# Whole fp32 matmuls of 64 tokens on alternating column halves, in place of split weights, from the B projection on

## The chip, the cores and the metric

The kernel runs on all 8 cores of one Trainium2 chip, the same program on each. Each core owns 64 of the 512 tokens; it computes what depends on all tokens itself and needs nothing from the other cores. The metric is device time in microseconds of the slowest core, the median of several runs. The cores are counted in two dies (0 to 3 and 4 to 7).

## The reference

One decoder layer on x of 512 tokens by 2048 channels, everything in float32:

```python
xn = rms_norm(h, pre_mix_g)
mix = hybrid_mixer(xn, ...)                # below
h = h + rms_norm(mix, post_mix_g)
ff = swiglu(rms_norm(h, pre_ffn_g), w_gate, w_up, w_down)
h = h + rms_norm(ff, post_ffn_g)

# hybrid_mixer
proj = xn @ w_in                           # 2048 x 10800
ya = (norm(hgrn2(...)) * a_norm_g * silu(ga)) @ w_proj_a     # 1024 x 2048
yb = nsa(...) @ w_proj_b                                     # 1024 x 2048
merged = sigmoid(merge_a) * ya + sigmoid(merge_b) * yb
return merged @ w_out                                        # 2048 x 2048
# swiglu: silu(h @ w_gate) * (h @ w_up) @ w_down, D_FF = 5632
```

The change concerns the matmuls with w_proj_b, w_proj_a, w_out, w_gate, w_up and w_down. Only the core's own 64 tokens go through them.

## The kernel before, in words

**Weights.** All weights come as one stream of 504 units. A unit is 128 partitions of 1024 floats, 512 KB: two contraction blocks of 128 rows by 512 output columns. `STREAM` is the order, `AT[name, q]` the place of unit q of block `name`. The first part (units 0 to 175) works on all 512 tokens in rounds C, F0, F1, K, V, I0, I1, with the core's own blocks (qa, sg, qb, ma, mb) between. The late part is 328 units: pb0 to pb3 (B projection, 4 units each), pa0 to pa3 (A projection, 4 each), o0 to o3 (8 each), g0, u0, g1, u1 ... g10, u10 (8 each), d0 to d3 (22 each). Every core reads every unit.

**Slots.** SyncE issues one transfer for each unit in stream order (`load`, L412, L420) into a ring of 4 KB-per-partition slots. It first waits until the unit that used the slot, or the tile that lay there, has been read. 8 slots exist from the start; 23 more become free while I0 and I1 end (the token tiles x_hi, x_lo and own_x_parts, and some others). So up to 31 units are on their way or waiting in the late part; 30 from g0 on, where one slot is taken out.

**The split.** TensorE multiplies rounded fp32 (fp32r) in one pass instead of several. To keep precision a unit is split: ScalarE copies it rounded into one of four w_hi tiles (`split_hi`, L1004), VectorE writes the rest, raw minus w_hi, over the raw slot as w_lo (`split_lo`, L1341). The two engines run the split three units ahead. The token side is split too: in the late part a tile holds the rounded 64 tokens in columns 0 to 63 and their rests in columns 64 to 127 (`hi_part` L1125, `lo_part` L1350). `own_tokens` (L872) then issues for each block of 128 rows one matmul with w_hi and one with w_lo, 128 columns wide, and rows 0 to 63 and 64 to 127 of the result in PSUM are added later. From I1 on every eighth unit is direct (`DIRECT`, L113): no split, one fp32 matmul for each block from the raw slot. The trace shows such a matmul as two records. All matmuls of this kind have line L498, the helper `mm`.

**After a block.** A block of 512 output columns ends in one bank of PSUM. ScalarE (VectorE for u) copies it to SBUF (own_out, up_out), and TensorE turns it to feature order and adds the two 64-row halves in one go with a matrix of two stacked identities (`turn_late`, `turn_gate`, `turn_up`; line L498 with consts,own_out or consts,up_out), or just adds the halves (`sum_out`, `sum_down`). These side matmuls stand at unit 2 of a later block in TensorE's order. There are 2 norms over 2048 channels in the late part, before g0 and after d3, and the square sums of a third within g0.

**Order.** It is written by hand: each engine runs through `STREAM` and calls its `side` at each unit. On TensorE and ScalarE and VectorE the side work stands in program order with the units.

**Column halves elsewhere.** `weigh_values` (L552) has fp32 matmuls with 64 stationary columns whose output goes to PSUM partitions 0 to 63 for one head and 64 to 127 for the next, first all of one head, then all of the other. For even steps the first of each head has only 32 rows.

Of the kernel before, what the change touches and what calls it, by code (L numbers as in the profile page):

```python
# [56 lines left out]
RAW_MORE = 23  # L57
Z_AT = 129.8125
DIRECT_EVERY = 8
# [52 lines left out]
FIRST_LATE = AT["I1", 7] + 1  # L112
DIRECT = [u >= FIRST_LATE and (u - FIRST_LATE) % DIRECT_EVERY == 2 for u in range(len(STREAM))]  # L113
# [47 lines left out]
def hybrid_block(nc, w, x_t, x_own, w_gate, vecs, consts, mask, rope_k, pe, w2, b2, g_post, g_postf, out):  # L161
    with ExitStack() as ctx:
# [9 lines left out]
        slot_at = [4 * (SPLIT_RING + r) for r in range(RAW_BASE)] + [48 + 4 * r for r in range(18)] + [121, Z_AT + 44, Z_AT + 48, Z_AT + 68, Z_AT + 74]  # L172
# [52 lines left out]
        def z(name, shape, dt, kb):  # L225
# [48 lines left out]
        OAS = z("oa_parts", [P, HEADS, P], F32R, 52)  # L274
# [14 lines left out]
        OBS = z("ob_parts", [P, PAIRS, P], F32R, 56)  # L289
# [14 lines left out]
        HF = z("hidden", [P, 2, 4 * OWN], F32, 42)  # L304
# [12 lines left out]
        hi_ready, lo_ready, unit_done, bank_done = sem("hi_ready"), sem("lo_ready"), sem("unit_done"), sem("bank_done")  # L317
        vec_in, con_in, cmp_in, kcs_in = (sem(n) for n in ("vec_in", "con_in", "cmp_in", "kcs_in"))
# [24 lines left out]
        ob_hi, ob_lo, st_done, st_ready, it_ready, ro_done, osq_ready, omean_done, ostd_ready, oa_ready, oa_hi, oa_lo = (  # L343
            sem(n) for n in ("ob_hi_ready", "ob_lo_ready", "st_done", "st_ready", "it_ready", "ro_done", "osq_ready",
                             "omean_done", "ostd_ready", "oa_ready", "oa_hi_ready", "oa_lo_ready"))
        late_out, late_turned, late_taken, m_ready, m_hi, m_lo = (sem(n) for n in (
            "late_out", "late_turned", "late_taken", "m_ready", "m_hi_ready", "m_lo_ready"))
        gp_in, gpf_in, gain_spread, gain_ready = sem("gp_and_x_in"), sem("gpf_in"), sem("gain_spread"), sem("gain_ready")
        o_out, o_summed, o_sq, o_gained, tot_ready, nstd_ready, h_ready, ht_done, hg_ready, h_hi, h_lo, rh_half, rh_ready = (
            sem(n) for n in ("o_out", "o_summed", "o_sq", "o_gained", "tot_ready", "nstd_ready", "h_ready", "ht_done",  # L350
                             "hg_ready", "h_hi_ready", "h_lo_ready", "rh_half", "rh_ready"))
        gate_out, up_out, gate_turned, up_turned, silu_done, hid_ready, hid_hi, hid_lo = (sem(n) for n in (
            "gate_out", "up_out", "gate_turned", "up_turned", "silu_done", "hid_ready", "hid_hi_ready", "hid_lo_ready"))
# [12 lines left out]
        for reader, slots in ((LAST_OWN_X, (16, 17)), (LAST_SCORE, (18, 19, 20, 21)), (LAST_VALUE, (22,))):  # L366
            freed[AT[reader]] = [RAW_BASE + r for r in slots] + freed.get(AT[reader], [])
        freed_by = {r: reader for reader, slots in freed.items() for r in slots}
        added = 0
        for u in range(len(STREAM)):  # L370
# [4 lines left out]

            if u == AT["g0", 0]:
                ring.remove(RAW_BASE + 21)
# [8 lines left out]
        def wait_split(engine, u):  # L386

            engine.wait_ge(lo_ready, SPLIT_NO[u] + 1)

# [21 lines left out]
        def _(sp):  # L411
            def load(u):  # L412
                r = slot_of[u]
                if before[u] is not None:

                    sp.wait_ge(unit_done, before[u] + 1)
                elif r >= RAW_BASE:

                    sp.wait_ge(unit_done, freed_by[r] + 1)
# [76 lines left out]
        def _(pe_):  # L496
# [282 lines left out]
            def spread_gain(n):  # L779
# [5 lines left out]
                else:  # L785

                    pe_.wait_ge(h_lo, 4)
# [84 lines left out]
            def own_tokens(u, name, q, parts, bank, last_q):  # L872
                side(name, q, 0)
                if DIRECT[u]:
                    pe_.wait_ge(landed[slot_of[u]], 16 * use_of[u])
                else:
                    wait_split(pe_, u)
                for j in range(2):
# [3 lines left out]
                    if DIRECT[u]:  # L882
# [28 lines left out]
            for u, (name, q) in enumerate(STREAM):  # L911
                if name in ROUND_NAMES:
                    all_tokens(u, name, q)
                elif name in OWN_BLOCKS:
# [10 lines left out]
                    if name == "pb0" and q == 0:  # L925
                        pe_.wait_ge(ob_lo, 1)
# [943 lines left out]
```

## Time and profile before

| | us |
|---|---|
| median of 3 runs | 1041.52 |
| lowest, highest run | 1040.31, 1057.74 |
| profiled execution: span of the slowest core (4) | 1046.8 |
| spans of all cores in it | 1023.0 to 1046.8 |
| TensorE matmul busy, slowest core | 983.1 (94%) |
| VectorE busy | 724.7 (69%) |
| ScalarE busy | 607.9 (58%) |
| read from HBM per core | 270.84 MB |

The span is measured from a core's first to its last instruction; the device time also holds what lies around it. Of the profiled execution the page gives the span alone. Busy shares are averages over the whole span. The DMA share is the mean busy share of the core's 16 DMA engines in a window, and a value near 1 means that all of them are busy throughout. PEclk is the granted TensorE clock, 1.00 being 2.4 GHz.

### The profile page before, as it was taken

What the parts mean: (1) busy time and instruction counts of PE and PEld (TensorE: products, weight loads), DVE (VectorE), ACT (ScalarE), POOL (GpSimd) and SP (SyncE); (2) the same over time, 40 slices, a digit from 0 to 9 for tenths busy, and PEclk for the clock granted to TensorE, in tenths of its full rate; (3) what the DMA queues carried; (4) which work ended last, traced back from release to release, by engine and by line L of the source; (5) the groups of instructions that cost most, each with busy time, mean ns of one, the idle gap of its engine ahead of it and who ended that gap; (6) DMA issues with size and microseconds to landing.
All of it is one profiled execution on the core that took longest, in us unless ns stands there. A gap on an engine that the chain in (4) does not pass through costs nothing.

```text
span 1046.8 us, 11982 instructions; the slowest of 8 cores (1023.0 to 1046.8 us)
## 1 busy us (share of the span) xinstructions
PE 983.1 (94%) x4417; PEld 732.8 (70%) x4425; DVE 724.7 (69%) x847; ACT 607.9 (58%) x743; POOL 42.8 (4%) x53
## 2 busy tenths in 40 slices
PE   8999999999999999999999999899999888878785
PEld 6888888888877867778888756565766556644442
DVE  5868546577878765454454988796898677766675
ACT  4745444565555554444445776786777666665564
POOL 5500000000000000000000000000000000000000
PEclk9888888999999999999998999998999898999999
DMA  8857556676668875337999999999999999999994
GB/s 268 265 152 218 164 169 181 188 220 197 181 201 242 264 215 146 120 121 255 317 330 330 332 324 340 321 335 330 325 337 323 340 329 332 334 329 336 322 340 147
DMA packets 77706, 275.30 MB, mean 263 GB/s; under 512 B 8896, under 2 KB 8944, under 8 KB 77584
## 3 DMA queue, kind: packets, MB, share of 16 engines
q1 hardware_dynamic: 75648, 270.18, 81.1%
q0 software_dynamic: 2000, 4.36, 1.7%
q8 instruction: 35, 0.57, 0.2%
q14 instruction: 23, 0.19, 0.1%
HBM read 270.84 MB, written 0.52 MB: 259 GB/s over the span
## 4 chain that ended last, share of the span: by engine, by line
PE 64%; DMA 21%; DVE 8%; ACT 4%; issue 2%; SPq 1%; DVEq 0%; ACTq 0%
PE ps L498 62%; DMA w_raw<-in_w 21%; DVE w_lo L1341 7%; ACT w_hi L1004 3%; PE ps L547 1%; SPq L420 1%; DVE up_out L1711 0%; PE ps L606 0%; DVEq L1334 0%; SPq L425 0%; DVE y L1761 0%; DVE hidden_parts L1350 0%; DVE negmax L1452 0%; ACT junk L1116 0%; DVE gated_b L1667 0%
## 5 line engine op out<-in xcount | busy, mean ns | idle before, releaser
L1341 DVE TENSOR_TENSOR w_lo<-w_raw,w_hi 128x1024 fp32r<-128x1024 f32 x463 | 554.9, 1230 | 243.4 <-ACT w_hi L1004 240.2
L1004 ACT ACTIVATE w_hi<-w_raw 128x1024 fp32r<-128x1024 f32 x463 | 474.0, 1053 | 322.9 <-PE ps L498 238.6
L498 PE MATMUL ps<-w_hi,h_parts 128*128 128x512 f32 x308 | 140.3, 455 | 6.4 <-DVE w_lo L1341 5.9
L498 PE MATMUL ps<-w_lo,h_parts 128*128 128x512 f32 x308 | 126.5, 411 | 0.0
L498 PE MATMUL ps<-x_hi,w_hi 128*128 128x512 f32 x256 | 107.2, 423 | 3.6 <-ACT w_hi L1004 3.2
L498 PE MATMUL ps<-x_hi,w_lo 128*128 128x512 f32 x256 | 105.1, 415 | 0.0
L498 PE MATMUL ps<-x_lo,w_hi 128*128 128x512 f32 x256 | 104.8, 414 | 0.0
L498 PE MATMUL ps<-w_hi,hidden_parts 128*128 128x512 f32 x154 | 69.4, 450 | 22.8 <-DVE w_lo L1341 21.8
L498 PEld LDWEIGHTS ps<-w_hi,h_parts 128*128 128x128 f32 x308 | 61.4, 199 | 40.8 <-DVE w_lo L1341 23.8
L498 PE MATMUL ps<-w_hi,own_x_parts 128*128 128x512 f32 x224 | 89.2, 398 | 0.0
L498 PE MATMUL ps<-w_lo,own_x_parts 128*128 128x512 f32 x224 | 89.0, 397 | 0.0
L498 PE MATMUL ps<-w_hi,x_hi 128*128 128x512 f32 x192 | 79.6, 414 | 0.0
L498 PE MATMUL ps<-w_hi,x_lo 128*128 128x512 f32 x192 | 75.1, 391 | 0.0
L498 PE MATMUL ps<-w_lo,x_hi 128*128 128x512 f32 x192 | 75.0, 391 | 0.0
L498 PEld LDWEIGHTS ps<-w_lo,h_parts 128*128 128x128 f32 x308 | 61.3, 199 | 16.0 <-issue 4.6
L498 PEld LDWEIGHTS ps<-w_hi,hidden_parts 128*128 128x128 f32 x154 | 29.4, 191 | 57.2 <-DVE w_lo L1341 47.2
L498 PEld LDWEIGHTS ps<-x_hi,w_hi 128*128 128x128 f32 x256 | 52.4, 205 | 14.7 <-ACT w_hi L1004 3.4
L498 PE MATMUL ps<-w_lo,hidden_parts 128*128 128x512 f32 x154 | 61.7, 401 | 0.0
L498 PEld LDWEIGHTS ps<-x_hi,w_lo 128*128 128x128 f32 x256 | 52.6, 206 | 10.9
L498 PEld LDWEIGHTS ps<-x_lo,w_hi 128*128 128x128 f32 x256 | 52.4, 205 | 9.8
L498 PEld LDWEIGHTS ps<-w_hi,own_x_parts 128*128 128x128 f32 x224 | 43.3, 193 | 9.7 <-DVE w_lo L1341 0.2
L498 PEld LDWEIGHTS ps<-w_lo,own_x_parts 128*128 128x128 f32 x224 | 43.3, 193 | 8.6
(318 smaller groups left out, 1134.8 us busy)
## 6 DMA issues: line engine op xcount, KB each, us to landing
w_raw<-in_w SPq DMA_DIRECT2D x504, 512.0 KB, 13.5
x_in<-in_x_t SPq DMA_DIRECT2D x8, 512.0 KB, 12.8
cmp_in_k<-cmp_in_k POOLq DMA_DIRECT2D x2, 256.0 KB, 6.4
cmp_in_v<-cmp_in_v POOLq DMA_DIRECT2D x2, 256.0 KB, 8.6
rope_k<-in_rope_k POOLq DMA_DIRECT2D x1, 512.0 KB, 7.3
keys_hi_over_lo<-keys_hi POOLq DMA_DIRECT2D x4, 128.0 KB, 4.4
keys_hi_over_lo<-keys POOLq DMA_DIRECT2D x4, 128.0 KB, 6.7
keys_lo_over_hi<-keys POOLq DMA_DIRECT2D x4, 128.0 KB, 5.0
```

The source lines that it names most:

```text
L420: sp.dma_start(raw[r][:], w[u]).then_inc(landed[r], 16)
L498: return nc.tensor.matmul(o, l, r, start=start, stop=stop, skip_group_check=True)
L547: o = nc.tensor.transpose(ps[:, 5, c * P:(c + 1) * P], PB[k % 3][:, c * P:(c + 1) * P], ident)
L1004: act_fn(whi[n % SPLIT_RING][:], raw[r][:], ACT.Copy).then_inc(hi_ready, 1)
L1341: tt(low[r][:], raw[r][:], whi[p][:].bitcast(F32), SUB).then_inc(lo_ready, 1)
```

## The change

- `DIRECT` is true for each unit from pb0 on. Nothing is split there, and the two units before pb0 belong to the first part.
- The late tiles hold 64 columns of whole fp32 tokens instead of 128 of parts: `OBF` and `OAF` are used as they are, `MS`, `XF`, `HS` keep their places at half the size. All calls of `hi_part` and of the late `lo_part`, and their counters, go. Matmuls wait for the value itself (`o_ready`, `oa_ready`, `m_ready`, `hg_ready`, `hid_ready`).
- The new `own_whole` issues for each unit two fp32 matmuls with 64 stationary columns: block 0 into PSUM partitions 0 to 63, block 1 into 64 to 127 of the same bank. The side work that added hi and lo rows adds even and odd blocks as it stands.
- Each half has its own counter: the last even matmul raises `even_done`, the odd one `unit_done`. `wait_unit` waits for both.
- Four more slots, where the w_hi ring was (0, 4, 8 and 12 KB), are free after the last own block mb3; and the slot that was taken out at g0 stays. By the code's own rule this gives 35 slots; loads 204 to 210 are the first that get one sooner.

```diff
-RAW_MORE = 23
+RAW_MORE = 27
-FIRST_LATE = AT["I1", 7] + 1
-DIRECT = [u >= FIRST_LATE and (u - FIRST_LATE) % DIRECT_EVERY == 2 for u in range(len(STREAM))]
+FIRST_LATE = AT["pb0", 0]
+DIRECT = [u >= FIRST_LATE for u in range(len(STREAM))]
...
-        MF = z("merged", [P, 2, 4, OWN], F32, 16)
-        MS = z("merged_parts", [P, DT, P], F32R, 20)
+        MS = z("merged", [P, DT, OWN], F32, 20)
...
-        XF = z("h_parts", [P, DT, P], F32R, 64)
-        HGF = z("h_gained", [P, 2, 4, OWN], F32, 28)
-        HS = z("hidden_parts", [P, FT, P], F32R, 12)
+        XF = z("h_gained", [P, DT, OWN], F32, 64)
+        HS = z("hidden", [P, FT, OWN], F32, 12)
...
-        for reader, slots in ((LAST_OWN_X, (16, 17)), (LAST_SCORE, (18, 19, 20, 21)), (LAST_VALUE, (22,))):
+        for reader, slots in ((LAST_OWN_X, (16, 17)), (LAST_SCORE, (18, 19, 20, 21)), (LAST_VALUE, (22,)),
+                              (LAST_OWN_X, (23, 24, 25, 26))):
...
-            if u == AT["g0", 0]:
-                ring.remove(RAW_BASE + 21)
...
+        def wait_unit(engine, u):
+
+            engine.wait_ge(unit_done, u + 1)
+            if DIRECT[u]:
+                engine.wait_ge(even_done, u - FIRST_LATE + 1)
+
...
-                    sp.wait_ge(unit_done, before[u] + 1)
+                    wait_unit(sp, before[u])
...
-                    if DIRECT[u]:
-                        done = mm(ps[:, bank, :], parts[:, k, :].bitcast(F32), raw[slot_of[u]][:, ws], k == 0, end)
-                    else:
-                        hi_w, lo_w = whi[SPLIT_NO[u] % SPLIT_RING], low[slot_of[u]]
-                        mm(ps[:, bank, :], parts[:, k, :], hi_w[:, ws], k == 0, False)
-                        done = mm(ps[:, bank, :], parts[:, k, :], lo_w[:, ws], False, end)
+                    hi_w, lo_w = whi[SPLIT_NO[u] % SPLIT_RING], low[slot_of[u]]
+                    mm(ps[:, bank, :], parts[:, k, :], hi_w[:, ws], k == 0, False)
+                    done = mm(ps[:, bank, :], parts[:, k, :], lo_w[:, ws], False, end)
                 done.then_inc(unit_done, 1)
+
+            def own_whole(u, name, q, tokens, bank, last_q):
+
+                side(name, q, 0)
+                pe_.wait_ge(landed[slot_of[u]], 16 * use_of[u])
+                for j in range(2):
+                    done = mm(ps[OWN * j:OWN * (j + 1), bank, :], tokens[:, 2 * q + j, :],
+                              raw[slot_of[u]][:, j * T:(j + 1) * T], q == 0, q == last_q)
+                    done.then_inc((even_done, unit_done)[j], 1)
...
-                    own_tokens(u, name, q, OAS, n % 2, 3)
+                    own_whole(u, name, q, OAF, n % 2, 3)
...
-                    own_tokens(u, name, q, MS, 4 + j % 2, 7)
+                    if j == 0 and q % 2 == 0:
+                        pe_.wait_ge(m_ready, q // 2 + 1)
+                    own_whole(u, name, q, MS, 4 + j % 2, 7)
...
-                act.wait_ge(unit_done, AT[name, n_units(name) - 1] + 1)
+                wait_unit(act, AT[name, n_units(name) - 1])
...
                 if name == "g0" and 2 <= q <= 5:
                     c = q - 2
+                    act.wait_ge(h_ready, c + 1)
...
-                    lo_part(MS[:, 4 * j:4 * j + 4, OWN:P], MF[:, j % 2], MS[:, 4 * j:4 * j + 4, 0:OWN], m_hi, j + 1, m_lo)
+                    m = MS[:, 4 * j:4 * j + 4, :]
+                    tt(m, tiles4(ps[:, 2 + j % 2, 0:4 * OWN]), SM[:, 0, j], MUL).then_inc(late_taken, 1)
+                    then()
+                    tt(m, m, YB[:, j], ADD).then_inc(m_ready, 1)
...
-                    tt(HF[:, j % 2, :], SL[:, j % 2, :], ps[:, 6 + j % 2, 4 * OWN:8 * OWN], MUL).then_inc(hid_ready, 1)
-                if here == ("d0", 3) or (name[0] == "g" and name != "g0" and q == 3):
-                    j = int(name[1:]) - 1 if name[0] == "g" else FB - 1
-                    lo_part(HS[:, 4 * j:4 * j + 4, OWN:P], tiles4(HF[:, j % 2, :]), HS[:, 4 * j:4 * j + 4, 0:OWN], hid_hi, j + 1, hid_lo)
+                    tt(HS[:, 4 * j:4 * j + 4, :], tiles4(SL[:, j % 2, :]), tiles4(ps[:, 6 + j % 2, 4 * OWN:8 * OWN]), MUL).then_inc(hid_ready, 1)
```

## Rows read from the trace of the kernel before

**Rows 1.** Span and mean granted TensorE clock of core 3
```profile
core 3: 1030.3 us, clock 0.972
```
**Rows 2.** Windows: PE, PEld, DVE, ACT, POOL busy, PEclk, DMA share, GB/s; cores 4, 3
```profile
25.00:185.00 160.00, 159.05 (x696) 134.04 (x695) 106.95 (x138) 79.99 (x95) 19.69 (x19) 0.83 0.64 191
...
25.00:185.00 160.00, 158.90 (x785) 131.95 (x784) 120.45 (x152) 90.02 (x109) 18.60 (x18) 1.00 0.69 213
```
**Rows 3.** The page's chain that ended last, by line
```profile
PE ps L498 62%; DMA w_raw<-in_w 21%; DVE w_lo L1341 7%; ACT w_hi L1004 3%; PE ps L547 1%; SPq L420 1%; DVE up_out L1711 0%; PE ps L606 0%; DVEq L1334 0%; SPq L425 0%; DVE y L1761 0%; DVE hidden_parts L1350 0%; DVE negmax L1452 0%; ACT junk L1116 0%; DVE gated_b L1667 0%
```
**Rows 4.** Windows of core 3 from round I1 to the end
```profile
480.00:520.00 40.00, 40.00 (x181) 33.10 (x180) 20.50 (x20) 17.48 (x21) 0.00 (x0) 1.00 1.00 327
...
540.00:560.00 20.00, 20.00 (x82) 16.22 (x81) 9.15 (x14) 9.34 (x14) 1.00 (x2) 0.71 0.98 288
560.00:580.00 20.00, 20.00 (x96) 15.06 (x95) 19.02 (x21) 15.83 (x22) 0.00 (x0) 1.00 1.00 311
580.00:600.00 20.00, 19.67 (x66) 10.96 (x66) 16.23 (x20) 15.48 (x20) 0.49 (x1) 0.91 1.00 344
...
700.00:800.00 100.00, 98.32 (x398) 67.14 (x397) 85.70 (x84) 74.58 (x86) 0.00 (x0) 0.98 1.00 329
...
900.00:1000.00 100.00, 81.20 (x260) 43.91 (x258) 68.95 (x59) 60.67 (x64) 0.00 (x0) 1.00 1.00 332
...
545.00:1018.00 473.00, 427.34 (x1606) 282.54 (x1607) 363.79 (x356) 320.44 (x378) 0.49 (x1) 0.95 0.99 327
```
**Rows 5.** SyncE's waits (500 to 600 us), DMA issues (550 to 560, 900 to 910), core 3
```profile
SPq L420 <- PE ps L498: 76.0, 46, 8.8
...
w_raw<-in_w SPq DMA_DIRECT2D x7, 512.0 KB, 7.0
...
w_raw<-in_w SPq DMA_DIRECT2D x8, 512.0 KB, 18.7
```
**Rows 6.** The page's costliest groups: the split of the weights
```profile
L1341 DVE TENSOR_TENSOR w_lo<-w_raw,w_hi 128x1024 fp32r<-128x1024 f32 x463 | 554.9, 1230 | 243.4 <-ACT w_hi L1004 240.2
L1004 ACT ACTIVATE w_hi<-w_raw 128x1024 fp32r<-128x1024 f32 x463 | 474.0, 1053 | 322.9 <-PE ps L498 238.6
```
**Rows 7.** Timeline of TensorE, core 4: start, duration of the run of records
```profile
704.16 0.39 PE L498 MATMUL ps<-w_lo,h_parts 128*128 128x512 f32 x1
704.39 1.88 PE L498 MATMUL ps<-w_raw,h_parts 128*128 128x512 f32 x4
...
706.34 0.40 PE L498 MATMUL ps<-w_lo,h_parts 128*128 128x512 f32 x1
...
707.04 1.00 PE L498 MATMUL ps<-consts,own_out 128*128 128x64 f32 x8
707.85 0.48 PE L498 MATMUL ps<-w_hi,h_parts 128*128 128x512 f32 x1
```
**Rows 8.** Core 3, probabilities by values: timeline, its durations (ns min/median/max), then its windows
```profile
374.24 0.68 PE L498 MATMUL ps<-probs_t,values 128*64 128x64 f32 x8
...
380.12 0.97 PE L498 MATMUL ps<-probs_t,values 128*64 128x64 f32 x16
...
L498 PE MATMUL ps<-probs_t,values x16: 222/222/270, 380.1 to 380.9; 128*64 128x64 f32 x16
...
375.20:375.43 0.23, 0.23 (x5) 0.23 (x6) 0.00 (x0) 1.00 0.64 232
380.40:380.63 0.23, 0.23 (x10) 0.23 (x9) 0.00 (x0) 1.00 0.09 36
```
**Rows 9.** Groups of TensorE, core 3, 545 to 1021 us: turns of the late blocks
```profile
L498 PE MATMUL ps<-consts,own_out 128*128 128x64 f32 x147 | 19.7, 279 | 3.1 <-ACT own_out L1287 3.1
L498 PE MATMUL ps<-consts,up_out 128*128 128x64 f32 x88 | 15.1, 327 | 10.9 <-DVE up_out L1711 8.4 <-issue 2.5
```
**Rows 10.** Timeline of core 3 after the last landing
```profile
1017.90 1.06 ACT L1004 ACTIVATE w_hi<-w_raw 128x1024 fp32r<-128x1024 f32 x1 [0.16 <-DMA w_raw<-in_w]
...
1021.52 0.60 ACT L1309 ACTIVATE own_out<-ps 128x512 f32<-128x512 f32 x1 [2.55 <-PE ps L498]
```

More of the change, by code:

```diff
@@ L169, in at @@
             return nc.alloc_sbuf_tensor_at(name, shape, dt, offset=base + int(kb * KB))
-        slot_at = [4 * (SPLIT_RING + r) for r in range(RAW_BASE)] + [48 + 4 * r for r in range(18)] + [121, Z_AT + 44, Z_AT + 48, Z_AT + 68, Z_AT + 74]
+        slot_at = [4 * (SPLIT_RING + r) for r in range(RAW_BASE)] + [48 + 4 * r for r in range(18)] + [121, Z_AT + 44, Z_AT + 48, Z_AT + 68, Z_AT + 74, 0, 4, 8, 12]
         raw = [at(f"w_raw{r}", [P, UNIT], F32, kb) for r, kb in enumerate(slot_at)]
@@ L785, in spread_gain @@
                 else:
-                    pe_.wait_ge(h_lo, 4)
+                    pe_.wait_ge(hg_ready, 4)
                     pe_.wait_ge(gpf_in, 16)
@@ L924, in _ @@
                             pe_.wait_ge(own_taken, n)
-                    if name == "pb0" and q == 0:
-                        pe_.wait_ge(ob_lo, 1)
-                    own_tokens(u, name, q, OBS if name[:2] == "pb" else XO, OWN_BANK.get(name, 4), n_units(name) - 1)
+                    if name[:2] == "pb":
+                        if name == "pb0" and q == 0:
+                            pe_.wait_ge(o_ready, PAIRS)
+                        own_whole(u, name, q, OBF, OWN_BANK[name], 3)
+                    else:
+                        own_tokens(u, name, q, XO, 4, 7)
                 elif name in ("w1k", "w1v"):
@@ L966, in _ @@
                     if (name, q) == ("g0", 0):
-                        own_tokens(u, "first", q, XF, bank, 7)
+                        own_whole(u, "first", q, XF, bank, 7)
                     else:
-                        own_tokens(u, name, q, XF, bank, 7)
+                        own_whole(u, name, q, XF, bank, 7)
                 else:
@@ L1221, in side @@
                         act_fn(m, m, ACT.Sigmoid)
-                if here == ("I1", 3):
-                    hi_part(OBS[:, :, 0:OWN], OBF[:], o_ready, PAIRS, ob_hi)
                 if here in (("pb0", 0), ("pb0", 2)):
@@ L1243, in side @@
                     act_fn(ob[n % 2][:], ps[:, n % 2, :], ACT.Copy).then_inc(late_out, 1)
-                if q == 3 and (name in LATE[1:] or name == "o0"):
-                    j = LATE.index(name) - 1 if name != "o0" else 3
-                    act.wait_ge(m_ready, j + 1)
-                    act_fn(MS[:, 4 * j:4 * j + 4, 0:OWN], MF[:, j % 2], ACT.Copy).then_inc(m_hi, 1)
                 if (name, q, 0) in SPREAD_AT:
@@ L1267, in side @@
                     norm_root(0)
-                    for c in range(4):
-                        hi_part(XF[:, 4 * c:4 * c + 4, 0:OWN], HGF[:, c % 2], hg_ready, c + 1, h_hi)
                 if name == "g0" and 2 <= q <= 5:
                     c = q - 2
+                    act.wait_ge(h_ready, c + 1)
                     act_fn(junk[:], H[:, c * T:(c + 1) * T], ACT.Square, accum_out=ssq[:, 1, c:c + 1]).then_inc(rh_half, 1)
@@ L1641, in side @@
                         lo_part(v, v, KH[:], parts_hi, PARTS.index(what) + 1, parts_lo)
-                if here == ("I1", 3):
-                    lo_part(OBS[:, :, OWN:P], OBF[:], OBS[:, :, 0:OWN], ob_hi, 1, ob_lo)
                 if here in (("I0", 7), ("I1", 7)):
@@ L1661, in side @@
                     tt(OAF[:], OAF[:], tiles8(ps[:, 6, :]), MUL).then_inc(oa_ready, 1)
-                if here == ("pb3", 0):
-                    lo_part(OAS[:, :, OWN:P], OAF[:], OAS[:, :, 0:OWN], oa_hi, 1, oa_lo)
                 if here == ("pa1", 0):
```

79 lines of the change are left out of this document (23 added, 56 removed).

## The prediction, made before the changed kernel had run

> **What bounds the kernel now.** Read the cores first. Cores 4 and 5 are not typical: core 4 was granted 0.83 of the full TensorE clock from 25 to 185 us where core 3 had 1.00, and spans 1046.8 us, as the page has it, against 1030.3 [rows 1, 2]. That lies in a part that the change leaves alone, so the sum is made on core 3, the slowest of the other six. Around its span lie 1041.52 - 1030.3 = 11.2 us of the median (1057.74 - 1046.8 = 10.9 if the highest run is the profiled one).
>
> The page's chain names TensorE for 62% of the span and the weight DMA for 21% [rows 3]. That reads like a TensorE bound with the split behind it. The windows of core 3 say something else for the stage that is changed [rows 4]: the 16 DMA engines are busy 0.98 to 1.00 of the time in nearly every window from 480 us to 1010 us, moving 311 to 344 GB/s with one dip of 288, and 332 GB/s in the last long window. One unit is 512 KB, so it costs 524288 B / 332 GB/s = 1.58 us. From 900 to 1000 us TensorE even waits 19 us. The chain goes back through whichever instruction released the last one, but the SyncE waits [rows 5] only decide how many transfers are queued behind the one being served; where the share is 1.00 the transfers themselves are late, and the queue is deep (18.7 us from issue to landing, 12 units). So the stage ends when 328 units have come in, whoever reads them.
>
> **The change part by part.**
>
> *The split goes.* 287 of the 328 late units lose a ScalarE rounding and a VectorE subtraction: 287 x 1053 ns = 302 us and 287 x 1230 ns = 353 us [rows 6]. Both lie beside the DMA; they are worth nothing in the middle of the stage and something only after the last landing (below). The roundings and subtractions of ob, oa, merged, h and hidden go too; the longest chain they sat in, before g0, is covered by up to 31 prefetched units, 31 x 1.58 = 49 us.
>
> *TensorE per unit.* Split: four records 0.23 us apart, 0.93 us. Direct: four records from 704.39 to 706.11 (706.34 less one 0.23 step), 1.72 us, so 0.43 us each [rows 7]. After, every unit is direct with half the columns: records A1 A2 on the low half, B1 B2 on the high half, each still 512 columns long and so still 0.43 us. If B1 streams beside A2 and the next A1 beside B2, a unit costs 2 x 0.43 = 0.86 us; if not, 1.72 us. The kernel already has fp32 matmuls of 64 columns that go to the low half and then to the high half (probabilities by values). Eight on one half take 0.68 us with the last one's 0.22, so they start about 0.06 us apart. Where both halves follow each other without a matmul of another shape between, 16 take 0.97 us, less than 16 x 0.06 + 0.22 = 1.18, and across the change of half 10 are in flight in 0.23 us against 5 in a stretch of the same length on one half [rows 8]. So halves do overlap in fp32. The records are short, and how far 512-column ones overlap is not shown; I take 0.86 us, with 1.72 as the other bound.
>
> *Side work on TensorE.* It is not changed. Eight records of a turn take 0.81 us [rows 7], 0.10 each: 147 + 88 of them [rows 9] make 24 us, the rest of the stage's small matmuls about 10, idle steps 7. pb0 to pb3 took 37.3 us, of which 14 x 0.93 + 2 x 1.72 = 16.5 were units, so 21 us side chain. Together 62 us. Need after: 328 x 0.86 + 62 = 344 us, in the 493 us from pb0's first matmul (524.7) to the last landing (1017.9). TensorE is then late nowhere for long.
>
> *Transfers.* Bytes and order are the same. Up to unit 203 each load waits for the same reader as before. From unit 204 on four more slots (the old w_hi ring) are free after mb3, so a load may run 35 units ahead instead of 31. That matters only where the queue ran shallow: 288 GB/s from 540 to 560 us, with 7.0 us from issue to landing (about 4 units) instead of 18.7 [rows 4, 5]. Against 332 GB/s that lost 2.7 us; the window at 560 lost 1.3. Four more units are 6.3 us of work for the queue just there. Bounds: 0 (the loss is contention among cores) and 4.0 us; I take 3, since the short queue is what the dip and no later window share.
>
> *The tail.* The last unit lands about 1017.9; rounding, a subtraction that stands behind another, four matmuls, and the copy to own_out starts at 1021.52: 3.6 us [rows 10]. After: A1, then A2, then B2, 3 x 0.43 + 0.2 = 1.5 us (1.9 without overlap). Gain 2.1 us. What follows (sum of halves, norm, store) stays.
>
> *The added waits.* SyncE, ScalarE and VectorE wait for two counters instead of one. The odd half is issued last and ends last, so the second wait is met when the first is: nothing. ScalarE now waits for h_ready before the squares in g0; VectorE wrote h before anything of g0 could run, so nothing.
>
> *Rate.* Whether transfers go faster when ScalarE and VectorE leave SBUF alone: from 500 on the kernel has stretches with them at half load and at full load. 480 to 520 (VectorE 20.5 of 40 us busy) gave 327 GB/s, 700 to 800 (85.7 of 100) 329 [rows 4]. No gain taken. The Trainium skill, HBM Reference, section Specifications (TRN2), gives about 358 GB/s as one core's share when both cores of a pair stream. No window here holds that rate; by it the transfers from 524.7 on would take 493 x 327 / 358 = 450 us, an estimate of 43 us less, and the sum would be 993.
>
> **Sum.** 1041.5 - 2.1 - 3 = 1036.4 us: no change by the 2% (21 us) that a measurement of this kernel can tell. On core 3's span: 1030.3 to about 1025.
>
> **The rivals.**
>
> *A, slower: the halves take turns.* A unit costs 4 x 0.43 = 1.72 us. pb: 16 x 1.72 + 21 = 48.5 us, to 573; the other 312 units 537 us, side work and idle 41, to 1151; tail 1.9 less, so own_out near 1151.5 and the end 8.8 us later, 1160 + 11.2 = 1171 us. It decides from (493 - 62) / 328 = 1.31 us per unit; below that the DMA still hides it. For it: no 512-column pair is in the trace. Against it: rows 8. Chance 0.08.
>
> *B, slower: the clock.* Overlap is real, but gaps after each unit let the clock fall to its lower level (1.2 of 2.4 GHz), at which a unit costs 1.72 us. At three quarters of the stage at that level: 328 x 1.51 + 62 = 557 us, 64 more than there are, about 1100 us. It needs more than half of the stage at that level (average 1.31). Against it: from 900 to 1000 us TensorE worked 0.93 us in each 1.58 and was granted 1.00 [rows 4]; after it works 0.86 in each 1.58 and at the lower level it would be busy without a pause. Chance 0.03.
>
> *C, faster: the transfers gain.* Less traffic in SBUF, deeper queue all along. The best 20 us window gave 344 GB/s; held from 562 to 1017 that is 455 x (1 - 331 / 344) = 17 us: 1019 us, just past 2%. For it: the rate moves between 311 and 344 with no cause that the windows show. Against: 332 and 329 in the long ones, with VectorE 69% and 86% busy. Chance 0.07.
>
> The forecast has the remaining 0.82.
>
> **The numbers.** Predicted 1036.4. Its own range is 1031 (both gains at their bound, a fast run) to 1044. The range reaches down past C to 1010 and up to 1048 for a small loss in rate; A and B, 0.11, stay outside. Faster by over 2%: half of C and a little, 0.05. Slower: A and B, 0.11. Same: 0.84.
>
> **What would show it.** Right: DMA share 1.00 and 330 GB/s from 500 to 1010 us, chain through the weight DMA for about half the span, ScalarE and VectorE nearly idle after 600 us, TensorE waiting for landings; two w_raw records in each 0.43 us, on alternate halves; a shorter dip at 540 to 560 us; own_out 1.5 us after the last landing. Overlap wrong: four records 0.43 us apart one after the other, DMA share near 0.9. Clock wrong: overlap but 0.86 us steps and a low granted clock. The sum is wrong if the last landing moves by more than 5 us while the share stays 1.00: then the rate, which I hold fixed, was set by what the engines do.

## The result, and the profile after

The changed kernel took 1034.33 us (median of 4 runs, 1033.73 to 1051.81); the kernel before, run beside it on the same chip, 1041.54 us. The ratio is 0.9934 with a 95% interval of [0.9918, 0.9951]: 7.2 us less, and by the 2% that counts as a difference, no change. The prediction said 1036.4, 5.1 us less than before; the interval is 5.1 to 8.5 us. Some runs in this case were disturbed on one or both dies; the ratios and the means leave them out.

The profiled run of after took 1034.12 us. The spans of its slowest core, 6, and of core 3, which stands beside [rows 1]:

```profile
core 3: 1029.7 us, clock 0.982
...
core 6: 1032.3 us, clock 0.976
```

The page of after (its slowest core) has this for the 40 slices, 25.8 us each:

```profile
PE 930.8 (90%) x4417; PEld 551.3 (53%) x4425; DVE 378.4 (37%) x539; ACT 313.1 (30%) x435; POOL 42.4 (4%) x53
...
PE   8999999999999999999999999997777777766775
...
DVE  4989467587888654454411102000000000000001
ACT  4755454646456544444421112010000000000000
...
PEclk9999999999999999999997989999999899999999
DMA  8968677776789955349999999999999999999995
GB/s 267 302 176 238 175 193 192 206 209 182 197 226 256 271 143 143 123 135 283 336 322 326 333 321 333 329 327 330 323 334 323 330 328 329 327 322 334 329 327 183
...
PE 54%; DMA 37%; DVE 4%; SPq 2%; ACT 1%; issue 1%; DVEq 1%; POOL 0%; ACTq 0%
PE ps L497 53%; DMA w_raw<-in_w 36%; SPq L419 1%; DVE w_lo L1325 1%; PE ps L546 1%; DMA cmp_in_v<-cmp_in_v 1%; DVEq L1318 0%; SPq L424 0%; ACT w_hi L1005 0%; DVE cmp_blocks_k L1360 0%; DVE cmp_blocks_v L1360 0%; PE ps L605 0%; DVE x_in L1489 0%; DVE cmp_lo_k L1334 0%; DVE y L1728 0%
```

VectorE was 724.7 us busy and is 378.4; ScalarE was 607.9 and is 313.1. Both rows are nearly zero from slice 26 on (645 us). Some 640 us of engine work are gone and the time moved by 7. The DMA row says why: it is 9 from the twentieth slice to the thirty-ninth, and the GB/s row stays between 321 and 336 there; the windows of [rows 4] said the same of before. The chain that ended last names the weight DMA for 36% where it had 21% [rows 3]; VectorE's w_lo went from 7% to 1%. It is not more than 36% because the chain goes back through TensorE as long as TensorE still works through units that landed earlier, on core 3 up to 687.2 us (start, duration, what):

```profile
626.01 61.18 PE ps L497 x299
687.20 20.23 DMA w_raw<-in_w
```

The windows of core 3 answer those of [rows 4] (columns: window; us, then busy us and records of PE, PEld, DVE, ACT, POOL; PEclk; DMA share; GB/s):

```profile
540.00:560.00 20.00, 20.00 (x79) 10.89 (x80) 3.12 (x8) 2.49 (x6) 1.00 (x2) 0.66 1.01 334
560.00:580.00 20.00, 20.00 (x105) 8.59 (x102) 2.93 (x5) 3.37 (x7) 0.00 (x0) 1.00 0.98 325
700.00:800.00 100.00, 74.28 (x314) 20.39 (x312) 4.69 (x8) 4.28 (x8) 0.00 (x0) 1.00 1.00 329
900.00:1000.00 100.00, 68.25 (x256) 13.91 (x254) 2.05 (x3) 3.84 (x9) 0.00 (x0) 1.00 1.00 328
...
545.00:1018.00 473.00, 383.33 (x1616) 117.61 (x1614) 29.23 (x57) 38.07 (x79) 0.53 (x2) 0.98 1.00 328
```

The dip at 540 is gone (288 before, 334 now) and the long windows are within 4 GB/s of what they were (329 and 332 before). TensorE, almost without pause before 700 us, is idle a quarter of the 700 window and a third of the 900 window. The timeline of TensorE on core 6 shows what it waits for, and that of core 3 the end (start, duration; in brackets the idle time before and its releaser):

```profile
700.20 1.08 PE L497 MATMUL ps<-w_raw,h_gained 128*64 128x512 f32 x4 [0.60 <-DMA w_raw<-in_w]
701.68 1.08 PE L497 MATMUL ps<-w_raw,h_gained 128*64 128x512 f32 x4 [0.40 <-DMA w_raw<-in_w]
```

```profile
1018.51 1.08 PE L497 MATMUL ps<-w_raw,hidden 128*64 128x512 f32 x4 [0.17 <-DMA w_raw<-in_w]
...
1019.76 1.08 PE L497 MATMUL ps<-w_raw,hidden 128*64 128x512 f32 x4 [0.17 <-DMA w_raw<-in_w]
1020.91 0.60 ACT L1293 ACTIVATE own_out<-ps 128x512 f32<-128x512 f32 x1 [28.58 <-PE ps L497]
```

Each unit's four records run in 1.08 us from their landing and the next unit lands 1.2 to 1.6 us after the last. The last unit lands about 1019.71 and the copy to own_out starts 1.2 us later, where it started 3.6 us later in [rows 10].

### The profile page after: what moved, and what is told of

Same layout as the page of the kernel before. It is cut to its first block, busy times and chain, and to the rows that moved or that the text cites. A ratio compares the mean times of both kernels' runs of the same rounds, so it can differ in the third digit from the quotient of the medians.

```text
span 1032.3 us, 11383 instructions; the slowest of 8 cores (1023.8 to 1032.3 us)
## 1 busy us (share of the span) xinstructions
PE 930.8 (90%) x4417; PEld 551.3 (53%) x4425; DVE 378.4 (37%) x539; ACT 313.1 (30%) x435; POOL 42.4 (4%) x53
## 4 chain that ended last, share of the span: by engine, by line
PE 54%; DMA 37%; DVE 4%; SPq 2%; ACT 1%; issue 1%; DVEq 1%; POOL 0%; ACTq 0%
PE ps L497 53%; DMA w_raw<-in_w 36%; SPq L419 1%; DVE w_lo L1325 1%; PE ps L546 1%; DMA cmp_in_v<-cmp_in_v 1%; DVEq L1318 0%; SPq L424 0%; ACT w_hi L1005 0%; DVE cmp_blocks_k L1360 0%; DVE cmp_blocks_v L1360 0%; PE ps L605 0%; DVE x_in L1489 0%; DVE cmp_lo_k L1334 0%; DVE y L1728 0%
## 5 line engine op out<-in xcount | busy, mean ns | idle before, releaser
L1325 DVE TENSOR_TENSOR w_lo<-w_raw,w_hi 128x1024 fp32r<-128x1024 f32 x176 | 209.5, 1235 | 111.4 <-ACT w_hi L1005 109.9
L1005 ACT ACTIVATE w_hi<-w_raw 128x1024 fp32r<-128x1024 f32 x176 | 176.8, 1051 | 169.9 <-PE ps L497 152.3
L497 PE MATMUL ps<-w_raw,h_gained 128*64 128x512 f32 x704 | 184.1, 629 | 46.2 <-DMA w_raw<-in_w 45.7
L497 PE MATMUL ps<-w_raw,hidden 128*64 128x512 f32 x352 | 97.7, 636 | 39.0 <-DMA w_raw<-in_w 37.8
L497 PEld LDWEIGHTS ps<-w_raw,h_gained 128*64 128x64 f32 x704 | 41.3, 139 | 170.7 <-DMA w_raw<-in_w 118.1
L497 PE MATMUL ps<-x_hi,w_lo 128*128 128x512 f32 x256 | 98.8, 390 | 0.0
L1683 DVE TENSOR_SCALAR up_out<-ps,rstd_h 128x512 f32<-128x512 f32 x11 | 8.3, 751 | 212.0 <-PE ps L497 212.0
L497 PEld LDWEIGHTS ps<-w_raw,hidden 128*64 128x64 f32 x352 | 19.1, 138 | 115.6 <-DMA w_raw<-in_w 94.7
L1275 ACT ACTIVATE own_out<-ps,rstd_h 128x512 f32<-128x512 f32 x11 | 7.6, 688 | 182.7 <-PE ps L497 182.7
L497 PEld LDWEIGHTS ps<-x_hi,w_lo 128*128 128x128 f32 x256 | 48.1, 188 | 10.4
L497 PEld LDWEIGHTS ps<-consts,own_out 128*128 128x128 f32 (+1 forms) x280 | 33.6, 189 | 19.2 <-issue 15.0
```

Source lines behind the costliest of these rows:

```text
L497: return nc.tensor.matmul(o, l, r, start=start, stop=stop, skip_group_check=True)
L1005: act_fn(whi[n % SPLIT_RING][:], raw[r][:], ACT.Copy).then_inc(hi_ready, 1)
L1275: act_fn(og[j % 2][:], ps[:, 4 * (j % 2), :], ACT.Identity, scale=rh[:]).then_inc(gate_out, 1)
L1325: tt(low[r][:], raw[r][:], whi[p][:].bitcast(F32), SUB).then_inc(lo_ready, 1)
L1683: ts(ou[j % 2][:], ps[:, 4 * (j % 2) + 1, :], rh[:], None, MUL).then_inc(up_out, 1)
```

## The experiments

Three more chips were used, and times are compared within one chip alone: the kernel before took 1034.94 us on the second (mean of its runs), 1035.21 on the third and 1034.04 on the fourth, against 1041.5 on the first.

**The two kernels again.** Before, unchanged, on the second chip and on the fourth; after, unchanged, on the third and the fourth.

> The kernel before, unchanged, for a profile that can stand beside the one of after. My sum took 11.2 us around core 3's span; the profile of after has only 1034.12 - 1032.3 = 1.8 us around the slowest span. If 1.8 holds here, the slowest core of before spans about 1039.7 us. Theory Q (queue): its DMA rate dips where pb0 to pb3 run (540 to 560 us) on every core, and its last landing is 4 to 5 us later than that of after. Rival T (traffic): no more of a dip than after has, but a lower rate in the long windows from 600 us on, 324 to 326 GB/s against 328.

> The kernel before on the same chip, for its profile. Its dip at 540 to 560 us is that of the 31-slot version, within 10 GB/s in the mean over the cores, and from its last landing to own_out it takes 3.6 us against 1.2; so its mean span is 2 to 3 us over that of the 31-slot version.

> After, unchanged, to stand beside the 31-slot version, which gave 0.9971 of before. In the first runs after stood at 0.9934. Theory Q (the four slots fill the dip and that moves the last landing): 0.993 to 0.995 again, with core spans 3 us under those of the 31-slot version. Rival F (the memory gives a fixed rate to all cores together, so what the queue gains at 540 to 560 us it gives back later; the mean core of after moved its last 250 units 1.6 us sooner than that of before and its last 10 units 1.4 us later): 0.997 as with 31 slots, and mean spans within 0.5 us of it.

> After once more, beside the 31- and 33-slot versions on one chip, since the two were timed on different chips so far (0.9934 and 0.9935 against 0.9971). Theory Q: 0.9935 again, 3 to 4 us under the 31-slot version here too. Rival X (the two chips differ): both within 0.1% of each other.

b_again took 1038.27 us and b_same 1036.07. After against before is 0.9935 [0.9911, 0.9959] on the third chip (1028.54 against 1035.21 us) and 0.9951 [0.9939, 0.9963] on the fourth (1028.78 against 1034.04). On the third chip these are three runs against five. So the gain repeats: 7.2, 6.7 and 5.3 us. The cores of b_same show how a time relates to its spans:

```profile
core 3: 1033.6 us, clock 0.967
...
core 7: 1034.3 us, clock 0.971
```

1036.07 - 1034.3 = 1.8 us. It is 1034.12 - 1032.3 = 1.8 in the profiled run of after, 1038.27 - 1036.5 = 1.8 in b_again, and 1.8 in the experiments below (1183.64 and 1181.8; 1045.42 and 1043.6). What lies around the slowest span is 1.8 us, not 11.2. And core 3 of the same kernel spanned 1033.0 and 1033.6 us in these two profiles where [rows 1] have 1030.3; in the 17 runs of before on the second chip beside these it spans 1022.0 to 1033.7. One core's span wanders by some us from run to run, and the time takes the longest of eight.

Two things that were expected of b_again did not come. Its last landing was to be 4 to 5 us later than that of after; in the mean of the cores it is 2.0 us earlier (1015.6 against 1017.5 us, on two chips). On one chip it is later, 1017.7 us in b_same against 1011.9 in a_35_same. And the dip at 540 to 560 us was to be on every core. It is on five of eight, and the granted clock tells which. Cores 2 and 5 of b_again:

```profile
540.00:560.00 20.00, 20.00 (x101) 15.99 (x100) 15.51 (x20) 14.42 (x20) 0.23 (x1) 0.95 1.01 324
```

```profile
540.00:560.00 20.00, 20.00 (x65) 15.31 (x65) 8.81 (x13) 7.83 (x11) 1.00 (x2) 0.57 1.02 267
```

In the three profiles of before (24 cores) the nine cores with a granted clock of 0.83 or more in this window have 312 to 346 GB/s; of the fifteen with 0.77 or less one has 330 and the others 227 to 293. TensorE frees the slots, and at the lower level it frees them later. No run changed the clock alone, so this stands as a match over cores, not as an experiment. With 35 slots the clock in the window is as low, 0.57 to 0.75 in after and a_35_same, and every core has 325 GB/s or more.

**Column halves taken away.** Both blocks of a unit go to the low half, one accumulation over both; block sums that belonged in the high half are not formed, so that side work adds stale rows.

```diff
-                    done = mm(ps[OWN * j:OWN * (j + 1), bank, :], tokens[:, 2 * q + j, :],
-                              raw[slot_of[u]][:, j * T:(j + 1) * T], q == 0, q == last_q)
+                    done = mm(ps[0:OWN, bank, :], tokens[:, 2 * q + j, :],
+                              raw[slot_of[u]][:, j * T:(j + 1) * T], 2 * q + j == 0, 2 * q + j == 2 * last_q + 1)
```

> After, but both blocks of a unit go to the low half of the columns, one after the other; the high half of the result is left as it was, so the sum of even and odd blocks is not the reference's. It prices rival A. All theories: a unit costs 4 x 0.43 = 1.72 us, TensorE is the bound of the late stage and the DMA share falls below 0.95; by the sum of the prediction, with 1.8 instead of 11.2 us around the span, 1160 + 2 = 1162 us. If halves on their own did not matter (overlap from the two banks or from the lack of waits), it stays below 1050 us.

It took 1183.64 us. Same stage, same bytes, same engines idle; only the place of the second block differs. Two windows of 0.30 and 0.20 us inside a steady run of units, first of after, then of this kernel, both on core 3:

```profile
650.20:650.50 0.30, 0.30 (x4) 0.10 (x2) 0.00 (x0) 0.00 (x0) 0.00 (x0) 1.00 1.43 355
650.70:650.90 0.20, 0.20 (x4) 0.03 (x2) 0.00 (x0) 0.00 (x0) 0.00 (x0) 1.00 1.59 266
```

```profile
800.20:800.50 0.30, 0.30 (x2) 0.14 (x1) 0.00 (x0) 0.00 (x0) 0.00 (x0) 1.00 1.05 369
800.70:800.90 0.20, 0.20 (x2) 0.07 (x1) 0.00 (x0) 0.00 (x0) 0.00 (x0) 1.00 1.06 430
...
700.00:800.00 100.00, 100.00 (x268) 34.42 (x267) 3.52 (x6) 7.93 (x13) 0.00 (x0) 1.00 0.84 268
```

Four matmul records are under way on two halves where two are on one, and there are two weight loads against one. The long runs of records give the step:

```profile
649.24 7.09 PE L497 MATMUL ps<-w_raw,h_gained 128*64 128x512 f32 x32
```

```profile
798.87 8.37 PE L497 MATMUL ps<-w_raw,h_gained 128*64 128x512 f32 x19
```

A pair alone shows 0.65 us (at pb0's start in the half-load kernel below). Less that for the last records, 32 records on two halves are 15 steps in 6.44 us, and 19 on one half are 18 steps in 7.72 us: 0.43 us a step in both, with two records in a step above and one below. So a unit costs 0.86 or 1.72 us. With 1.72 TensorE is busy without a pause, the DMA share falls to 0.84, and the stage is TensorE's. The expectation had 1162 us; most of the 22 us it was short is side work, taken up below. The overlap of the halves is what carries the change.

The Trainium skill, TensorEngine Tiling (Array Packing), section When to Use Tiling, states for column tiling that "LHS free dimension is 64 → 2× column tiling". The trace agrees in fp32: 0.86 against 1.72 us for a unit.

**The split taken away alone.** The kernel before with every unit from pb0 on direct, that is one fp32 matmul of 128 columns for each block, with the token parts left as they are.

```diff
-DIRECT = [u >= FIRST_LATE and (u - FIRST_LATE) % DIRECT_EVERY == 2 for u in range(len(STREAM))]
+DIRECT = [u >= AT["pb0", 0] for u in range(len(STREAM))]
```

> Before, with every unit from pb0 on direct: whole fp32 weights, but against the 128 columns of token parts, so that no halves are used. It says whether it is the end of the split or the halves that carry the change. All theories: 1.72 us a unit as with one half, so the one-half run's 1183.6 us within 5, with ScalarE and VectorE idle in the late stage. If 64 columns are cheaper to load than 128 and that counts, it is slower than that run by up to 328 x 4 x 0.05 = 66 us.

It took 1167.74 us, 12.8% over before. Core 3:

```profile
700.00:800.00 100.00, 100.00 (x273) 46.10 (x272) 5.99 (x12) 7.24 (x14) 0.00 (x0) 1.00 0.84 274
```

A unit costs 1.72 us, whether 64 or 128 columns are used. The expectation, the 1183.6 us of the one-half run within 5, missed: it is 15.9 us less. On core 3 pb0 starts 4.5 us sooner (525.0 against 529.6), pb0 to pb3 take 5 us less and g0 to u10 8.5 us less, with records 0.43 us apart in both; why stays open. ScalarE and VectorE are as idle as after the change and it does not help. Dropping the split is affordable only with the second half of the columns.

**The split's work put back, without its result.** 31 slots, and for every late unit a ScalarE copy to the old w_hi ring and a VectorE subtraction over that copy; the slot is handed on only when both are done. TensorE does not wait for them.

```diff
+            def echo_copy(v):
+                ...
+                act_fn(whi[n % SPLIT_RING][:], raw[slot_of[v]][:], ACT.Copy).then_inc(echo_hi, 1)
...
+            def echo_rest(v):
+                ...
+                tt(h, raw[slot_of[v]][:], h.bitcast(F32), SUB).then_inc(echo_lo, 1)
...
+                    if DIRECT[before[u]]:
+                        sp.wait_ge(echo_lo, before[u] - FIRST_LATE + 1)
```

> After with 31 slots, and ScalarE and VectorE do the split's work for every late unit again (one 128x1024 copy and one subtraction each, into the four old w_hi tiles); TensorE does not wait for it, but a slot is loaded again only when both are through with it. Theory Q2 (the split held the slots back): the time returns part of the way, 1037 to 1039 us, by a dip at 540 to 560 us, and the long windows keep 328 GB/s. Theory T (traffic in SBUF slows the transfers): 1038 to 1040 us by a lower rate everywhere after 600 us. If only the four slots count (Q): no change against a_lead31.

Against before 0.9974 [0.9962, 0.9987]; mean 1032.34 us. The partner with the same 31 slots and no echo had 1032.05 (below). Core 3:

```profile
700.00:800.00 100.00, 86.72 (x382) 31.48 (x384) 87.92 (x82) 76.97 (x84) 0.00 (x0) 0.94 1.00 326
900.00:1000.00 100.00, 67.50 (x258) 14.67 (x258) 78.56 (x67) 68.83 (x73) 0.00 (x0) 1.00 1.00 332
```

The same windows of the partner, a_lead31, same core and chip:

```profile
700.00:800.00 100.00, 74.99 (x316) 20.54 (x316) 4.69 (x8) 4.29 (x8) 0.00 (x0) 1.00 1.00 330
900.00:1000.00 100.00, 70.03 (x262) 13.81 (x258) 2.05 (x3) 3.84 (x9) 0.00 (x0) 1.00 1.00 330
```

VectorE is 88 of 100 us busy again, ScalarE 77, and 326 and 332 GB/s come in, against 330 and 330. The expectations of a loss (1037 to 1040 us) did not come. The two engines' work and slots held a little longer cost at most about 1 us: the difference of the pair is 0.3 us in the time, with nine and seven runs, and 1.1 us in the mean of all core spans (1027.6 against 1026.6).

**Slots.** After without the four extra slots, on the second chip and again on the fourth, and there with two of the four.

```diff
-RAW_MORE = 27
+RAW_MORE = 23
...
-        slot_at = [...] + [121, Z_AT + 44, Z_AT + 48, Z_AT + 68, Z_AT + 74, 0, 4, 8, 12]
+        slot_at = [...] + [121, Z_AT + 44, Z_AT + 48, Z_AT + 68, Z_AT + 74]
...
-                              (LAST_OWN_X, (23, 24, 25, 26))):
```

> After, with 31 slots as before instead of 35. Theory Q, in the form of the prediction: the four slots filled the dip, so 3 us come back, about 1037 us, and the window 540 to 560 us shows under 310 GB/s again. Rival Q2: slots come free sooner because no unit waits for its split, and the four are not needed: 1034 to 1035 us. Theory T says the same as Q2 for this run.

> The 31-slot version once more. Theory Q: 0.997, a dip to about 290 GB/s at 540 to 560 us in the mean over the cores, where the 35-slot version has 330 or more. Rival X: as the 35-slot version.

> Two of the four slots. Theory Q: between the two, 0.995 to 0.996, with a dip to 305 to 320 GB/s. If one threshold decides (the queue only has to hold anything at all), as the 35-slot version.

| fourth chip | ratio to before, 95% | mean | GB/s 540 to 560, mean of 8 cores |
|---|---|---|---|
| before | 1 | 1034.04 us | 277 |
| after, 31 slots | 0.9985 [0.9974, 0.9995] | 1032.40 | 281 |
| after, 33 slots | 0.9945 [0.9932, 0.9958] | 1028.44 | 320 |
| after, 35 slots | 0.9951 [0.9939, 0.9963] | 1028.78 | 334 |

On the second chip 31 slots gave 0.9971 [0.9961, 0.9981] (1032.05 us). The windows of core 0 on the fourth chip, 31 slots, then 33, then 35:

```profile
540.00:560.00 20.00, 20.00 (x82) 9.47 (x80) 3.12 (x8) 2.72 (x7) 1.01 (x2) 0.70 0.85 249
```

```profile
540.00:560.00 20.00, 20.00 (x86) 9.76 (x84) 2.99 (x8) 2.63 (x7) 0.78 (x2) 0.74 0.95 307
```

```profile
540.00:560.00 20.00, 20.00 (x82) 9.82 (x82) 2.62 (x8) 2.50 (x6) 0.40 (x1) 0.70 1.01 336
```

In the mean of the cores the dip is there in every kernel with 31 slots (before, a_31_same, a_lead31 with 285 and a_echo with 282) and gone with 35. What happens in it stands in the GB/s row of core 3 from 550 to 560 us (40 slices of 0.25 us) with the issues below it (count, size, median us from issue to landing), first of a_lead31, then of after:

```profile
GB/s 344 410 459 246 131 164 213 213 246 393 377 393 262 295 377 311 442 328 82 66 49 66 0 33 197 16 16 180 360 344 360 393 328 410 344 442 442 377 459 344
...
w_raw<-in_w SPq DMA_DIRECT2D x7, 512.0 KB, 6.7
```

```profile
GB/s 197 295 197 150 295 152 188 250 256 184 213 377 360 442 393 410 426 393 442 377 426 410 393 442 377 442 377 426 426 442 393 360 393 328 393 279 393 344 328 180
...
w_raw<-in_w SPq DMA_DIRECT2D x5, 512.0 KB, 10.8
```

With 31 slots the rate falls to nearly nothing for some 2.3 us from 554.5 us on and is full on both sides: the queue runs dry. By the time from issue to landing it holds at most four units there, as in [rows 5], 4 x 1.58 = 6.3 us of work, and SyncE's longest wait for TensorE to have read the next slot outlasts that. On this core SyncE issues again from 554.08 us on, and the bytes flow again only from 556.8 us on, so a wait costs its start-up too. SyncE's waits for a slot on core 0 from 535 to 565 us (total, times, longest), of a_31_same and of a_35_same:

```profile
SPq L386 <- PE ps L496: 27.1, 14, 9.2
```

```profile
SPq L387 <- PE ps L497: 25.0, 15, 6.2
```

These are core 0's. The wait itself is not shorter with 35 slots everywhere: on cores 3 and 6 the longest is 8.3 and 9.3 us in a_35_same, 8.3 and 8.7 in a_31_same. What differs is how much work is queued when it begins.

Counting the slices of 0.25 us below 120 GB/s between 500 and 620 us, the mean core has 2.7 us of them in b_same, 1.6 in a_31_same, 0.6 in a_33_same and 0.2 in a_35_same. These are single profiles: a_lead31, the same kernel as a_31_same, has 2.4, and b_again has 1.4. The slices count only the emptiest part of the loss, 1.4 us between a_31_same and a_35_same, where the rates of the window make it 20 x (1 - 281 / 334) = 3.2 us. Stretches near 150 to 250 GB/s are in every kernel. In some of them other transfers stand: from 549 to 553 us of after those of another queue take 38% of the 16 engines' time. In others none do: from 551.00 to 552.25 us the share of a_lead31 is 0.75 at 193 GB/s, so the queue is short there too. The four slots are worth 1032.40 - 1028.78 = 3.6 us, the two 4.0, which is the same within the intervals. Two units more, 3.2 us, outlast the wait nearly everywhere, so the second two add little: by the window's rate, 320 to 334 GB/s, 0.8 us, which is below what the times tell. In the mean of all core spans the 33-slot version lies between the two, as expected: 1027.4, 1024.3 and 1023.1 us with 31, 33 and 35. What 31 slots leave to gain against before is 1.6 us on the fourth chip and 2.9 on the second; in the profiles of the fourth it is 13.0 us from the last weight packet to the end of the core in b_same and 10.4 in a_35_same (means of eight cores), 2.6 less. The mean span of before, expected 2 to 3 us over that of the 31-slot version, is 1.3 over it (1028.7 and 1027.4).

**The rate.** Is 330 GB/s a property of the transfers, or held down by TensorE's reads of the slots? The late matmuls read 128 of the 512 columns of each block; the other output columns are left out. All bytes are still loaded.

```diff
-                    done = mm(ps[OWN * j:OWN * (j + 1), bank, :], tokens[:, 2 * q + j, :],
-                              raw[slot_of[u]][:, j * T:(j + 1) * T], q == 0, q == last_q)
+                    done = mm(ps[OWN * j:OWN * (j + 1), bank, 0:P], tokens[:, 2 * q + j, :],
+                              raw[slot_of[u]][:, j * T:j * T + P], q == 0, q == last_q)
```

> After, with late matmuls that read 128 of 512 weight columns (the rest of the result is left as it was, so the output is not the reference's). TensorE's work and its reads of SBUF fall to a quarter, the transfers stay. Theory D (the transfers are the bound and nothing on the engines sets their rate): within 1.5 us of after, less about 0.65 us for the shorter last unit; 326 to 332 GB/s. Rival R (TensorE's reads of the raw slots are why after's long windows show 328 where before has 332): 332 to 335 GB/s and 4 to 8 us faster.

It took 1045.42 us. Cores 4 and 5 span 1041.8 and 1043.6 us, and 1044.3 and 1039.2 in a_again on the same chip; the other six span 1019.5 to 1027.7 us, where those of a_again span 1020.4 to 1024.7. So nothing is gained. Core 1:

```profile
700.00:800.00 100.00, 57.76 (x316) 33.24 (x316) 4.69 (x8) 4.29 (x8) 0.00 (x0) 0.50 1.00 332
...
900.00:1000.00 100.00, 46.79 (x259) 20.25 (x258) 2.05 (x3) 3.84 (x9) 0.00 (x0) 0.53 1.00 332
```

332 GB/s with a quarter of TensorE's reading and ScalarE and VectorE nearly idle. Together with a_echo: the rate is the transfers' own, 326 to 334 GB/s on core 3 in the windows of 100 us from 700 us on whatever three engines do. The Trainium skill, HBM Reference, section Specifications (TRN2), gives about 358 GB/s as the share of a core. No window of 100 us from 500 us on reaches it on any core; the fullest, core 6 of b_same from 600 to 700 us, holds 338. The measured rate decides.

**Half the bytes.** Each late unit is loaded only in its first 512 columns (256 KB, rows of 2 KB), and both matmuls read these; the second weight block is left out.

```diff
+                if DIRECT[u]:
+                    sp.dma_start(raw[r][:, 0:T], w[u][:, 0:T]).then_inc(landed[r], 16)
...
-                              raw[slot_of[u]][:, j * T:(j + 1) * T], q == 0, q == last_q)
+                              raw[slot_of[u]][:, 0:T], q == 0, q == last_q)
```

> After, with half of each late unit loaded (columns 0 to 511, 2 KB a partition), and both blocks of matmuls read that half; the output is not the reference's. It shows what comes next when the transfers are taken away. If 2 KB rows move at the same 328 GB/s, 0.8 us a unit: TensorE becomes the bound, 328 x 0.86 + 62 us from about 524 us on, so 1034 - (493 - 344) = 885 us, DMA share under 1. Had the halves not overlapped it would stay near 1180 us. If 2 KB rows are served no faster than 4 KB rows it stays at 1030 us.

It took 901.03 us where 885 was expected; the side work is 20 us more than was put in, taken up below. Core 3, a window and the chain (start, duration, what):

```profile
700.00:800.00 100.00, 100.00 (x500) 39.21 (x498) 7.03 (x12) 6.43 (x12) 0.00 (x0) 1.00 0.88 260
```

```profile
623.31 265.54 PE ps L500 x1276
888.87 0.61 ACT own_out L1296
```

One unbroken piece of TensorE, 265.5 us for the 264 units from g0 on. pb0's first matmul starts at 524.77, so the 328 units and everything between them cost 888.9 - 524.8 = 364 us, of which the units are 328 x 0.86 = 282. With half the transfers out of the way TensorE ends the stage some 125 us sooner (this core spans 897.7 us, in a_again 1023.0), which shows from the other side that the transfers bound it after the change.

## Why the prediction was right, and where it was not

**What bounds the late stage: right.** Share 1.00 and 328 GB/s from 545 to 1018 us, bytes unchanged; halving them took 127 us off (1028.54 to 901.03, one chip), while more engine work within the DMA's time (a_echo) added at most about 1 us. One sign was off: the weight DMA has 36% of the chain and not about half.

**The split is worth nothing mid-stage: right, to about 1 us.** a_echo puts both engines' load back and differs from its partner by 0.3 us in the time and 1.1 in the mean span.

**TensorE per unit, 0.86 us: right in size, not in how.** The prediction had B1 beside A2 and the next A1 beside B2, a half step apart. In the records both halves go in step: on core 3 the pairs start at 650.153 and 650.159, and at 650.582 and 650.589. A unit that stands alone is therefore two steps and the end of the last, 1.08 us with its records, not three.

**Side work on TensorE, 62 us: wrong.** The half load gives 364 - 282 = 82. 524.8 to 623.3 us hold 64 units (55 us) and 43 of side chain, turns and the norm before g0; 265.5 us hold 264 units (227) and 38. Of the first part pb0 to pb3 take 36.5 us (524.8 to 561.3) with 14 of units, so 23 of side chain, near the 21 of the prediction; and from g0 on there are 38, where it had 41 for everything behind pb3. What the sum left out is some 20 us of side work from pa0 to the norm before g0. It did not matter, since 129 us of the 493 are left instead of 149, but it moved rival A: with 82 the stage would end at 524.7 + 328 x 1.72 + 82 = 1171, and own_out of a_one_half starts at 1173.0. The prediction had 1151.5 there. That its 1171 us for the whole is only 13 us off is one error against another: own_out 21.5 us too early, and 11.2 us around the span instead of 1.8. The point from which TensorE decides is (493 - 82) / 328 = 1.25 us a unit, not 1.31.

**Transfers, -3 us from four more slots: right place, size a little low.** 3.6 us on the fourth chip with 35 slots, 4.0 with 33, both about the upper bound of 4.0. The reason for taking 3 (2.7 from the first window and some of the 1.3 of the next) left out most of the second window's loss: from 560 to 580 us the mean of the cores is 318 GB/s in a_31_same and 329 in a_35_same, 0.7 us more. On the profile of core 3 alone none of it shows: the last landing was 1017.9 us before and is 1019.7 after, so the gain stands on means over runs and cores of one chip. The 0 of the lower bound, contention, is excluded by the slots. The prediction called the queue short and thereby slower; the slices show full rate on both sides of a stretch in which the queue is empty, so what counts is the longest wait of SyncE against the work that is queued. Nor did the prediction ask why the wait is so long just there, though [rows 4] have a granted clock of 0.71 in that window: the dip goes with the lower clock, core by core.

**The tail, -2.1 us: right, slightly low.** 3.6 to 1.2 us, so 2.4; the lone unit's 1.5 should have been 1.2, the step above. By the spans of the fourth chip it is 2.6. The ratios of the 31-slot versions give 1.6 and 2.9 us for the same thing, so these are consistent only to about 1 us.

**Rate unchanged: right** (a_echo, a_short_mm), and with it rival C falls. **Rival B** was not met: the clock stayed at 1.00 in the 700 and 900 windows of after. What it said of a unit at the lower level can be read, as some units of pb0 to pb3 ran at it. Core 3 of after, a window and a unit within it:

```profile
546.00:550.00 4.00, 4.00 (x15) 2.27 (x15) 0.00 (x0) 0.38 (x1) 0.00 (x0) 0.50 1.03 323
...
547.20 1.98 PE L497 MATMUL ps<-w_raw,ob 128*64 128x512 f32 x4
```

A unit that stands alone takes 1.98 us there against 1.08 at 1.00, two steps of some 0.9 us and the end of the last, near the 1.72 of the prediction. Its price of 1100 us for the whole stage is untested.

**The 11.2 us around the span: wrong, and it was the base of the sum.** The median of before was taken as core 3's span of 1030.3 plus 11.2. The runs show 1.8 us around the slowest span, in every run. So 1041.5 needs a slowest core of 1039.7, and the 1030.3 of [rows 1] was not it: the profiled run, at 1046.8 + 1.8 = 1048.6, is none of the three runs whose times were given (1040.31, 1041.52, 1057.74). The match that the prediction offered (1057.74 - 1046.8 = 10.9) was chance. The sum came out because both of its terms lie on every core and could be taken off a median as well as off a span. The forecast for core 3's span itself, 1025, was 1029.7: a single core cannot be forecast to 5 us when it moves by 10 from run to run.

**The sum.** -2.1 - 3 = -5.1 us; measured -5.3 on the fourth chip, -6.7 on the third, -7.2 on the first, for which it was made and where 5.1 is the end of the interval. By the terms as measured, 2.4 + 3.6 = 6.0. The last us between the chips is not explained.

## What to carry to other kernels

Where the DMA share is 1.00, removing work from the engines buys only what stands after the last landing, and what the freed memory lets the queue do in the few windows where it runs shallow; look for those windows first, core by core and with the granted clock beside them. fp32 matmuls with 64 stationary columns on alternating halves halve TensorE's time per weight block, and this is what lets a split be dropped; without it the same edit cost 12.8%. Add to a profiled span only what a run shows around its own slowest core.

## What the runs showed of the hardware that was not expected

- The two column halves run in step: records start 6 to 7 ns apart, two in each 0.43 us, so even one unit alone is over in 1.08 us at a granted clock of 1.00 and in 1.98 at 0.50.
- An fp32 matmul costs the same 0.43 us a record on 64 and on 128 columns (a_one_half, b_all_direct).
- In a_short_mm the granted clock was 0.50 in the 700 window and 0.53 in the 900 window (the lower level, 1.2 GHz, nearly throughout), where TensorE had four 128-column records a unit and waited for landings between them. Nothing was lost: a unit's records take 0.70 us at that level, of 1.58 between landings.
- Around the dry stretch of a_lead31 the rate is full with some four units queued (6.7 us from issue to landing; 373 GB/s from 557 to 559 us), and next to nothing (58 GB/s from 554.50 to 556.75) when SyncE's wait outlasts them.
- The dip in DMA rate goes with the clock that TensorE is granted: in the three profiles of before, 312 to 346 GB/s at 0.83 and more, 227 to 293 on all but one core at 0.77 and less.
